# A decoder trunk with expert retrieval: all dots of a half are gathered ahead of the sums of both of its blocks

## What was changed

The list `STEPS` becomes U0, U1, V0, V1 for each half. The spreading of the second block's weights (`spread_weights`) stands at the last step of V0 in the list, as the spread tile is read by all of V0; `load_h`, which copies the next block's tokens to the tile `h_now`, keeps its place behind the first block's spreading. The second block's first 8 steps of dots (3 before) read their tokens from `htok`, and the later ones from `h_now`.

```diff
+H_FROM = 8
...
-            STEPS += u0 + u1[:LEAD]
-            STEPS += v0[:-LEAD] + u1[LEAD:] + v0[-LEAD:] + v1
+            STEPS += u0 + u1 + v0 + v1
...
         turn_at = {n + LEAD: b for n, b in u_end.items()}
         sums_at = {n + (b % TBH == 0): b for n, b in v_end.items()}
+        spread_at = {at_step["V", b - 1, BLOCK_STEPS - 1] if b % TBH else n: b for n, b in turn_at.items()}
...
-                if j == LEAD:
+                if j == H_FROM:
                     dve.wait_ge(sem["h_loaded"], 2 * (b + 1))
-                h = htok[:, b // TBH % 2, b % TBH] if j < LEAD else h_now[:].rearrange("p a b -> p (a b)")
+                h = htok[:, b // TBH % 2, b % TBH] if j < H_FROM else h_now[:].rearrange("p a b -> p (a b)")
...
-                    if s in turn_at:
-                        spread_weights(turn_at[s])
-                        if turn_at[s] % TBH == 0:
-                            load_h(turn_at[s] + 1)
+                    if s in spread_at:
+                        spread_weights(spread_at[s])
+                        if spread_at[s] % TBH == 0:
+                            load_h(spread_at[s] + 1)
```

## The computation

```python
def peer_ffn(h, w_q, sub_keys, u_tab, v_tab):
    ...
    def block(xb):                      # 128 tokens
        ...                             # top-k: idx and gate, 128 experts for each token
        a = jax.nn.gelu(jnp.einsum('td,thkd->thk', xb, u_tab[idx]), approximate=False)
        w = gate * a
        return jnp.einsum('thk,thkd->td', w, v_tab[idx])

def reference(x, c, ...):
    for layer in range(2):
        ...
        x = x + g1 * mix                # GLA in layer 0, FoX in layer 1
        h = adaln(x, sh2, sc2)
        x = x + g2 * peer_ffn(h, ...)
    return x
```

## Where the time went without the edit

| what | value |
|---|---|
| time, median of 3 (lowest to highest) | 3442.72 us (3442.32 to 3444.39) |
| the profiled execution's own time, its span | 3442.35 us, 3440.2 us |
| granted TensorE clock, mean | 0.824 |
| busy: PE, DVE, ACT, POOL | 63%, 60%, 12%, 63% |
| HBM read, mean rate | 1253.56 MB, 365 GB/s |
| gathers: packets, bytes | 294912, 1073.87 MB |
| dots on DVE (1024 elements, from `h_now`) | x976, 1217 ns each |
| sums on PE | x4096, 611 ns each |
| negated maximum of a head's scores (DVE) | x64, 491 ns each |

### Profiler output for the unedited kernel

One profiled execution on the slowest core, in us unless ns is written; L12 is line 12 of the kernel. 1 busy time (PEld: TensorE's weight loads), 2 busy tenths in 40 slices (PEclk: granted clock), 3 DMA queues, 4 the chain that ended last, 5 costly groups with the idle time before them and its releaser, 6 DMA issues. The chain is left out here.

```text
span 3440.2 us, 29515 instructions
## 1 busy us (share of the span) xinstructions
PE 2175.2 (63%) x10056; PEld 1189.3 (35%) x10056; DVE 2065.7 (60%) x4390; ACT 403.1 (12%) x753; POOL 2162.0 (63%) x2117
## 2 busy tenths in 40 slices
PE   4858002687756788698837787799774730471077
PEld 3847001445641166334621176333561100110011
DVE  6863999614979177604889077512779459308900
ACT  2234001101100031211100021111110000000000
POOL 2564246676647765577557755367566777777775
PEclk8979555899879998698879998599787975796599
DMA  8657379899999999999999999689999999999999
GB/s 339 230 189 294 138 249 382 336 416 385 375 415 356 395 383 419 349 419 419 406 382 347 412 382 419 252 350 395 355 412 329 391 419 420 420 420 420 420 419 366
DMA packets 347310, 1257.64 MB, mean 366 GB/s; under 512 B 38416, under 2 KB 40592, under 8 KB 347168
## 3 DMA queue, kind: packets, MB, share of 16 engines
q0 software_dynamic: 294912, 1073.87, 78.7%
q1 hardware_dynamic: 45920, 158.87, 11.8%
q10 hardware_dynamic: 6336, 23.07, 1.9%
HBM read 1253.56 MB, written 2.10 MB: 365 GB/s over the span
## 5 line engine op out<-in xcount | busy, mean ns | idle before, releaser
L1550 POOL DMA_INDIRECT ring<-in_u,idx x1024 | 967.3, 945 | 665.0 <-DVE dots L858 425.4
L858 DVE CUSTOM_DVE_ANT_0 ring<-ring,h_now 128x1024 f32<-128x1024 f32 x976 | 1160.3, 1217 | 295.2 <-DMA ring<-in_u,idx 287.5
L1550 POOL DMA_INDIRECT ring<-in_v,idx_by_k x1024 | 1011.5, 988 | 408.0 <-issue 248.2
L336 PE MATMUL acc<-ring,spread 128*32 128x512 f32 x4096 | 934.0, 611 | 505.1 <-DMA ring<-in_v,idx_by_k 502.3
L336 PEld LDWEIGHTS acc<-ring,spread 128*32 128x32 f32 x4096 | 218.1, 110 | 1124.2 <-issue 1113.0
L422 PE MATMUL bank<-hT,wring 128*128 128x256 f32 x2048 | 461.1, 388 | 12.4 <-ACT tmp L1353 12.4
L422 PEld LDWEIGHTS bank<-hT,wring 128*128 128x128 f32 x2048 | 396.5, 195 | 79.7 <-issue 23.7
L1181 DVE TENSOR_REDUCE f_nm<-bank 128x1 f32<-128x128 f32 (+3 forms) x64 | 31.3, 491 | 324.9 <-PE bank L652 324.8
L1563 POOL TENSOR_TENSOR ring<-ring,htok 128x1024 f32<-128x1024 f32 x48 | 133.4, 2793 | 125.3 <-DMA ring<-in_mt 125.2
L858 DVE CUSTOM_DVE_ANT_0 ring<-ring,htok 128x1024 f32<-128x1024 f32 x48 | 57.4, 1226 | 248.5 <-DMA ring<-in_u,idx 248.1
L1353 ACT ACTIVATE tmp<-bank 128x256 f32<-128x256 f32 (+3 forms) x212 | 90.5, 436 | 507.6 <-PE bank L422 364.0
(11 more groups left out here) (159 smaller groups left out, 2214.3 us busy)
## 6 DMA issues: line engine op xcount, KB each, us to landing
wring<-in_wt SPq DMA_DIRECT2D x224, 512.0 KB, 6.6
ring<-in_mt SPq DMA_DIRECT2D x68, 512.0 KB, 9.0
ring<-in_mt ACTq DMA_DIRECT2D x44, 512.0 KB, 5.1
ring<-in_u,idx POOLq DMA_INDIRECT x1024, 10.9
ring<-in_v,idx_by_k POOLq DMA_INDIRECT x1024, 7.5
xT<-in_xt SPq DMA_DIRECT2D x1, 2048.0 KB, 8.3
out_xt<-xT SPq DMA_DIRECT2D x2, 1024.0 KB, 10.1
htok<-in_crow SPq DMA_DIRECT2D x1, 512.0 KB, 9.1
```

Of the source, the lines that this page charges most:

```text
L336: mm = pe.matmul(acc[g * QUAD:(g + 1) * QUAD, c], spread[:, g, t * QUAD:(t + 1) * QUAD], ring[:, slot_of(s, i), 512 * c:512 * (c + 1)], st ...
L858: dve.tensor_tensor_reduce(u, u, h, 1.0, 0.0, ALU.mult, ALU.add, dots[:, b % 2, k:k + 1]).then_inc(sem["dot_ready"], 1)
L1550: pool.indirect_dma_start(ring[:, slot_of(s, i)], None, table, bass.IndirectOffsetOnAxis(ap=rows, axis=0))\
```

## Expected

Gathers at 420 GB/s were taken as the bound where the change acts, starved where dense work gets too few steps. Second half +100, first half +60, GLA +10 and top-k -10 gave +160 us: 3600 us, range 3510 to 3680.

## On the chip

The kernel now needs 3.4% more time.

The changed kernel takes 3559.43 us (median of 3, 3558.09 to 3560.13) against 3442.72 us before: 1.0337 times the time before, 95% interval 1.0314 to 1.0361, or 116.7 us more. Its profiled execution has a span of 3557.6 us. These are the clock, DMA and bytes lines of its page, in 40 slices of 89 us; the mean rate over the span fell from 365 to 353 GB/s, and the bytes are the same.

A forecast was written before the change was run, and what follows sets the result against it.

The forecast's parts named there:

- Heads in the second half: FoX attention, second half: 32 heads among dots, estimated 255 us holding 100 us of gathers; 155 lost against 55, so +100 us.
- the term before: Gather time already lost in second-half FoX attention with the old order, put at about 55 us.
- Heads in the first half: FoX attention, first half: 32 heads at an estimated 5.5 us among dots; 75 us lost against 15, so +60 us.
- GLA, top-k and the last window: GLA's levels among dots may cost 10 us; top-k beside sums alone gives back 10; last half stays at 420 GB/s.
- The lost time isn't made up: After the starved stretches, the rest of each half is bound by gathers, so the starved time is not recovered.
- The way to the other side: Attention among dots: TensorE's clock at 1.00, not 0.50; heads about 4 us, hardly any starving, 3425 us; faster given 0.06.

## Afterwards

### Why the prediction was right

The prediction was 3600 us (3510 to 3680), slower; measured were 3559.43 us. The kernel is bound by its gathers (420 GB/s, 2.5 us for a step of two), and TensorE's program hands the steps out by credit: 1.3 steps of dots or 3.6 steps of sums beside one head of attention (one of 16 heads for one block of 128 queries; a half has 32).

**The main cause.** With the new order all heads of FoX's attention stand among dots. A head of the second half takes 7.80 us, with TensorE granted half its clock in most stretches, and gets gathers for 3.1 us, so DMA is at 139 to 199 GB/s for 200 us. Among sums, before, it was at 395 to 419 GB/s for 120 us of the same attention. By the rate lost in stretches of 40 us, attention lost 146 us of gathers in the second half (67 before) and 57 us in the first (15 before), and the two windows beside FoX grew by 73 and 32 of the 117 us. That it is the handing out, and not dots beside attention as such, is shown: with the new order kept, a price of 1.2 instead of 2.3 for a step of dots in attention and of 1.6 instead of 0.8 for a step of sums from there on, the kernel took 3449.34 us, within 0.3% of the kernel before, with second-half heads no shorter (7.93 us) and TensorE's clock no higher than 0.60 of full speed in most of their attention. With the old order put back beside FoX alone it took 3464.28 us. Whether the old order would also gain from the two new prices was not run.

**Heads in the second half: the loss nearly right, the term before too small.** The prediction took 8.0 us a head (255 us for 32) and so 155 us lost, against 55 before, +100 us. The trace shows 7.80 us, 146 lost and 67 before, +79. The term before was taken too small: attention there also lost gathers at its end, where dots came back (287 GB/s in 2400 to 2440 us).

**Heads in the first half: mis-sized.** The prediction took 5.5 us a head, estimated from a stretch with four heads in 20 us, and so 75 us lost against 15 before, +60 us. A head takes 4.92 us over all 32, and attention lost 57 us against 15, +42. Together with the second half this is 39 of the 43 us between 160 and 117.

**GLA, top-k and the last window: right as far as the runs tell.** Levels of GLA among dots were put at +10 us; the stretch up to the end of the first window grew by 11.9 us. That is a loose measure, as with the old kernel short of one matmul of FoX, which has the same first window, this stretch was itself 7.7 us longer (1224.7 us) than in the profile before; in all six kernels with the new order there it was 1226.1 to 1231.5 us. Relief beside top-k was put at -10 us over both halves. The windows beside FoX grew by 10 and 6 us less than their attention lost, so it was about 16 us, if all of that came from top-k. The last window, with nothing dense beside it, took 645.7 us against 645.1 us.

**The lost time isn't made up: right.** After attention both kernels have gathers at 400 to 420 GB/s in most stretches, so nothing is left to catch up with. A run that only handed out more dots in attention showed the other side of this: attention of the second half was at 302 to 348 GB/s for 160 us, yet the kernel took 3604.22 us, as in the first half the steps were gone by 1960 us and 120 us of top-k had 46 to 158 GB/s, and the second half ran dry in the same way.

**The way to the other side: a real lever, not taken by the change.** The prediction named TensorE's clock: 0.50 of full speed in attention among dots, and heads of about 4 us and hardly any loss if it were 1.00. With the new order it was 0.50 in nearly all of those stretches, while in the old order most of the second half's attention, among sums, had 0.94 to 1.00. With four small matmuls added to each head, whose results nothing reads, the clock was 1.00 from 2240 to 2360 us in the second half and 0.63 to 0.79 in the first; a second-half head took 5.29 us (of them 1.06 us the added ones, so some 4.2 us without them), and the kernel 3474.71 us. So about three quarters of the loss (85 of 117 us) came back. That hardly anything would starve at the higher clock did not hold: a head of 5.3 us gets only 3.1 us of gathers, and DMA was at 238 to 266 GB/s; even at 4.2 us a head, by this estimate, a quarter of the gather time would be lost. The Trainium skill, in "TensorE: Matmul & The Clock Gate", Part 1, says that the throttled state is the default and activity releases it, with the two levels 1.2 and 2.4 GHz. The runs agree: added matmuls alone took the granted clock in the second half's attention from 0.50 to 1.00.

The highest rate that any stretch shows, 420 GB/s, is told by the Trainium skill too: "HBM Reference", Specifications (TRN2), puts a core that streams alone at about 425 GB/s. The trace agrees, with 419 to 420 GB/s over 300 us on end.

### What to carry to other kernels

Where one engine's program hands out background transfers by a fixed price, the price has to fit the time that the foreground takes in that stretch, for each kind of step: read the length of one foreground unit and the transfers it gets, and compare. Reordering two kinds of background work changes which of them meets a slow, chained foreground, and a kernel tuned for one order can have the wrong prices for the other, as here. Count the steps left over as well, since a stage that needs them later (here top-k) pays for those spent early.

### What the hardware showed

From 2240 to 2440 us of the changed kernel, in attention, TensorE's granted clock was 0.50 in four stretches of 40 us, with TensorE busy 33.0 to 34.6 us in each, and 0.67 in the fifth. Its longest idle time there that ended with a wait was 1.4 us. Four more 128x128 matmuls in a head (1.06 us) brought the clock to 1.00 with the busy time hardly changed, 35.5 to 36.2 of 40 us. In the same changed kernel, stretches with the sums alone were granted 1.00 with less busy time:

```profile
3240.00:3280.00 40.00, 30.62 (x130) 7.32 (x128) 0.00 (x0) 0.00 (x0) 30.24 (x33) 1.00 1.03 419
```

So how busy the engine is in the profile did not tell the clock here. And work added to an engine on the path made the kernel 85 us faster.
